# A hybrid decoder step: three output-projection units placed ahead of the last group of cached values

### What is the reference?

```python
def mem_attend(xn, k, v, wq, wo):
    B, T, _ = xn.shape
    q = (xn @ wq).reshape(B, T, MEM_HEADS, MEM_HEAD_DIM)
    s = jnp.einsum('bthd,bmhd->bhtm', q, k.astype(q.dtype)).astype(jnp.float32) * (MEM_HEAD_DIM ** -0.5)
    p = jax.nn.softmax(s, axis=-1).astype(xn.dtype)
    o = jnp.einsum('bhtm,bmhd->bthd', p, v.astype(xn.dtype)).reshape(B, T, D_MODEL)
    return o @ wo
...
x = x + mem_attend(rmsnorm(x, P['norm_mem'][l]), mk, mv, P['w_mq'][l], P['w_mo'][l])
```

### What was edited?

In the stream the first three `mo` units move ahead of the last group of `vc` units, and the host packs the stream in the new order. ScalarE splits these three after the prompt's third output block and not between the last four; VectorE splits them before it copies `o8`. The fourth unit is split after the prompt's last block.

```diff
--- before.py
+++ after.py
@@ -90,6 +90,8 @@
 
 KEYS_FIRST = (3, 2)
 
+EARLY = NBUF
+
 LATE = {0: [("kn", 0, 3), ("kf", 1, 2)], 1: [("kn", 1, 3)]}
 
 
@@ -113,7 +115,12 @@
     for l in range(DEPTH):
         for kind, n in (("in", 12), ("mk", 2 * KEYS_FIRST[l]), ("mv", 8), ("out", 8), ("kn", 2), ("mq", 4), ("vc", 16), ("mo", 8)):
             if kind == "vc":
-                out.extend((kind, l, 4 * h + pair) for pair in range(4) for h in range(NH))
+                for pair in range(4):
+                    if pair == 3:
+                        add("mo", l, EARLY)
+                    out.extend((kind, l, 4 * h + pair) for h in range(NH))
+            elif kind == "mo":
+                out.extend((kind, l, i) for i in range(EARLY, n))
             else:
                 add(kind, l, n)
             if kind == "mq":
@@ -1198,8 +1205,8 @@
                     n = tiles[("pv", l, m)]
                     wait_full(act, n)
                     A(xhi[:, m, 0:TP], bank(n)[:, 0:TP], ACT.Copy).then_inc(oh_ready, 1)
-                    if m >= 4:
-                        S.upto(start("mo", l) + m - 3)
+                    if m == 2:
+                        S.upto(start("mo", l) + EARLY)
                 S.upto(start("mo", l) + 4)
                 nxt = start("kf", l) if l % 2 == 0 else NSPLIT
                 if l % 2 == 0:
@@ -1635,7 +1643,7 @@
                 after(chain[0])
                 for m in range(4, KC):
                     prompt_low(m)
-                    S.upto(start("mo", l) + m - 3)
+                S.upto(start("mo", l) + 4)
                 nxt = start("kf", l) if l % 2 == 0 else NSPLIT
                 if l % 2 == 0:
                     gained_low(l + 1, 2 * l + 1)
```

### What does the profiler show before the change?

One profiled execution on the slowest core, in us unless ns is written; L12 is line 12 of the kernel. 1 busy time (PEld: TensorE's weight loads), 2 busy tenths in 40 slices (PEclk: granted clock), 3 DMA queues, 4 the chain that ended last, 5 costly groups with the idle time before them and its releaser, 6 DMA issues.

```text
span 1202.2 us, 19971 instructions
## 1 busy us (share of the span) xinstructions
PE 1121.9 (93%) x7698; PEld 1040.3 (87%) x7698; DVE 795.1 (66%) x1125; ACT 645.1 (54%) x864; POOL 19.9 (2%) x38
## 2 busy tenths in 40 slices
PE   6998997899999998998987889999999999999995
PEld 5998985799999998998866869898989899889994
DVE  5689633565645555976533457885888788768884
ACT  5676433454334445674432327765766667566762
POOL 0010000000000000000000000000000000000000
PEclk9999999899999999999997859998999999889998
DMA  8454598545555554544685417994989598759871
GB/s 330 144 166 124 158 357 317 211 156 189 182 178 179 187 178 132 176 135 158 239 323 209 169 48 271 341 349 139 366 297 353 206 354 305 289 196 363 304 268 38
DMA packets 64276, 273.00 MB, mean 227 GB/s; under 512 B 7328, under 2 KB 7584, under 8 KB 63552
## 3 DMA queue, kind: packets, MB, share of 16 engines
q1 hardware_dynamic: 62352, 264.33, 62.1%
q0 software_dynamic: 1408, 7.12, 1.7%
q10 hardware_dynamic: 432, 0.38, 0.1%
HBM read 265.83 MB, written 5.98 MB: 226 GB/s over the span
## 4 chain that ended last, share of the span: by engine, by line
PE 71%; DVE 15%; ACT 6%; DMA 4%; issue 3%; SPq 0%; DVEq 0%; ACTq 0%
PE bank L596 10%; PE bank L597 10%; PE bank L598 10%; PE bank L593 10%; PE bank L594 9%; PE bank L595 9%; DVE wl L1402 4%; DMA ring<-dense 3%; PE bank L880 3%; ACT wh L1025 2%; PE bank L621 2%; DVE rstd L1397 2%; PE bank L881 1%; DVE wl L1670 1%; DVE sq L1413 1%
## 5 line engine op out<-in xcount | busy, mean ns | idle before, releaser
L1670 DVE TENSOR_TENSOR wl<-ring,wh 128x1408 fp32r<-128x1408 f32 x192 | 310.4, 1625 | 62.6 <-ACT wh L1268 62.4
L1402 DVE TENSOR_TENSOR wl<-ring,wh 128x1024 fp32r<-128x1024 f32 x170 | 207.2, 1223 | 193.1 <-ACT wh L1025 192.2
L1268 ACT ACTIVATE wh<-ring 128x1408 fp32r<-128x1408 f32 x189 | 261.0, 1381 | 87.8 <-PE bank L598 87.5
L593 PE MATMUL bank<-xh,wh 128*128 128x264 f32 x928 | 273.6, 295 | 27.9 <-DVE xl L1418 14.1
L594 PE MATMUL bank<-xl,wh 128*128 128x264 f32 x928 | 269.0, 290 | 0.0
L595 PE MATMUL bank<-xh,wl 128*128 128x264 f32 x928 | 268.1, 289 | 0.0
L1025 ACT ACTIVATE wh<-ring 128x1024 fp32r<-128x1024 f32 x170 | 178.9, 1056 | 165.3 <-PE bank L595 142.7
L597 PE MATMUL bank<-wh,xl 128*128 128x352 f32 (+4 forms) x736 | 245.0, 333 | 0.0
L593 PEld LDWEIGHTS bank<-xh,wh 128*128 128x128 f32 x928 | 180.2, 194 | 36.7 <-issue 23.1
L594 PEld LDWEIGHTS bank<-xl,wh 128*128 128x128 f32 x928 | 180.7, 195 | 0.0
L595 PEld LDWEIGHTS bank<-xh,wl 128*128 128x128 f32 x928 | 180.1, 194 | 0.0
(11 more groups left out here) (222 smaller groups left out, 1394.1 us busy)
## 6 DMA issues: line engine op xcount, KB each, us to landing
ring<-experts SPq DMA_DIRECT2D x192, 704.0 KB, 5.9
ring<-dense SPq DMA_DIRECT2D x234, 512.0 KB, 3.8
o_k<-kv POOLq DMA_DIRECT2D x2, 1024.0 KB, 4.4
o_v<-kv POOLq DMA_DIRECT2D x2, 1024.0 KB, 7.8
x<-xT SPq DMA_DIRECT2D x2, 528.0 KB, 5.0
o_y<-sq SPq DMA_DIRECT2D x4, 264.0 KB, 2.1
gatew<-gate_w POOLq DMA_DIRECT2D x2, 512.0 KB, 8.2
mem<-memT SPq DMA_DIRECT2D x1, 1024.0 KB, 13.3
```

Source lines behind the costliest of these rows:

```text
L593: mm(out, s_hi, m_hi, start=start, stop=False)
L1268: A(wh[:, jj % NBUF, :], eraw(jj % ESLOTS), ACT.Copy).then_inc(ehi_ready, 1)
L1402: V.tensor_tensor(wl[:, k % NBUF, 0:UNIT], raw(u), wh[:, k % NBUF, 0:UNIT].bitcast(F32), ALU.subtract)\
L1670: V.tensor_tensor(wl[:, jj % NBUF, :], eraw(jj % ESLOTS), wh[:, jj % NBUF, :].bitcast(F32), ALU.subtract)\
```

### How long did it take before?

| | |
|---|---|
| time, median of three runs | 1193.41 us |
| the profiled execution's own time | 1204.01 us |
| its span in the profile | 1202.2 us |
| PE busy | 1121.9 us (93%) |
| DVE busy | 795.1 us (66%) |
| ACT busy | 645.1 us (54%) |
| DMA queue of the stream | 264.33 MB, 62.1% of 16 engines |

### What was expected?

TensorE was taken to bound the whole kernel, the stream the attention's last part. Layer 0's 1 to 2 us loss and layer 1's possible 1 to 2 us win summed to near nothing: 1195 us, range 1187 to 1207.

### Did it help?

The edit cost 0.71% of the run time.

The kernel after took 1202.32 us in the median (1196.52 to 1211.01), the kernel before 1193.32 us beside it (1187.74 to 1206.66): a ratio of 1.0071, 95% interval 1.0046 to 1.0095. The ratios are not exactly the quotients of the medians (which lie 9.0 us apart here). Single executions of one kernel lie up to 20 us apart, so what follows is mostly read from distances inside a layer, not from totals.

A forecast was written before the change was run, and what follows sets the result against it.

The forecast's parts named there:

- near nothing: Whole kernel: late landing, splits out of the chain and clock changes over both layers nearly cancel, giving 1195 us.
- The stream bounds this part: Attention's last part, 202 to 216 us: DMA engines 98% busy at 362 GB/s, both late groups start when their units land.
- three units ahead of the last group make it land 4.3 us later: Before the last group of cached values: 1.57 MB more goes ahead, 4.3 us at 362 GB/s.
- Taking the splits out of the chain ahead of the projection saves 2.3 us: TensorE's 4.03 us wait before the projection: without three 1.23 us VectorE splits, some 2.3 us saved.
- the projection then starts at full clock and saves 2.8 us: Projection's start: 5.6 us at half speed after the wait lose 2.8 us today, which the change would avoid.
- the small value products run slow and lose 2.5 us: Last group of cached values: its small products run at slow clock after TensorE's rest, losing about 2.5 us.
- The clock's turn: TensorE rests some 6 us before the last group, so the small value products, not the projection, run slow.
- Layer 0 ends 1 to 2 us behind, layer 1 wins 1 to 2 us: Per layer: layer 0 ends 1 to 2 us later; layer 1, with a smaller shift, may win 1 to 2 us.
- The strongest way to a slower kernel: Both layers: the landing's 4.3 us paid in full and no clock won back, 1202 us, still within 2%.

### Why the kernel became slower, and the prediction was near

The forecast was 1195 us in a range of 1187 to 1207; measured were 1202.32 us, a ratio of 1.0071 (1.0046 to 1.0095), which is within the range, but a loss that is real where "near nothing" was forecast. The time was met because the range is 20 us wide; the terms of its sum were off by up to 0.8 us each, all but one of them against the change, and layer 1 was expected to win.

The main cause is that the three projection units make the last group of cached values land later, and by two ties at once, so that a layer took 32.7 us instead of 29.4 from its second group of cached values to the split of its fourth projection unit. Three units of bytes pass ahead of it, and, as they fill the slots that the second group left free in a ring of 8, three of its four loads must wait until TensorE has read the third group. The last group started 10.3 us behind the third on average over four layers of two traces, where it had been 5.2 us. With the ring's tie alone taken away (the early units in memory of their own) no loss was seen in the time, 1197.20 us beside 1196.84 us, ratio 1.0005 (0.9961 to 1.0050), and a layer took 30.7 us: more than half of its loss was gone. With the bytes alone taken away the loss stayed: 1200.76 us, ratio 1.0050, 33.9 us a layer, and the DMA stood idle for some 4 us. With both away the kernel was faster than before: 1189.31 us beside 1196.84 us, ratio 0.9952, 27.7 us a layer.

Point by point:

- *The stream bounds this part; three units ahead of the last group make it land 4.3 us later in a full queue.* The term was mis-sized, for the ring was left out. It measured 5.1 us on average (10.3 against 5.2). The bytes alone, with the queue full at 418 GB/s, gave 8.9 us between the groups, so 3.7 us; the other 1.4 us are the ring, through which a third group read at half clock holds back the loads. "In a queue that has no gap" is what failed: the queue ran dry while it waited, for about 1.3 us where the third group took 3.6 us, and for some 4 us with the bytes away.
- *Taking the splits out of the chain ahead of the projection saves 2.3 us, and the projection then starts at full clock and saves 2.8 us, while the small value products run slow and lose 2.5 us.* Together that is a gain of 2.6 us behind the landing. The traces have 16.8 us from the last group to the split of the fourth projection unit before and 15.3 us after, on average over four layers each: a gain of 1.5 us. The direction is right: with the splits put back, and the stream left as changed, this stretch took 19.7 us and the kernel 1210.50 us. The clock's turn came as said: the last group took 3.5 to 3.6 us after a rest of 5 to 7 us. By terms, on average over the four layers: TensorE's wait ahead of the projection fell from 4.0 to 1.45 us, a gain of 2.5; from the projection's start to the fourth split passed 3.2 us instead of 5.4, a gain of 2.2; but from the last group up to that wait the slow products took 3.2 us longer, not 2.5. That agrees with the kernel whose rests were filled with 4.5 and 9.7 us of unread products: at full clock throughout, its stretch behind the last group took 12.0 us, 3.3 us less than after.
- *Layer 0 ends 1 to 2 us behind, layer 1 wins 1 to 2 us.* Layer 0 lost 4.8 us and layer 1 lost 1.9 us, on average over two traces. Layer 1 was set apart by its slow third group in the one trace at hand. That is no property of the layer: whether the third group is read in 1.9 us or in up to 3.6 us changes from one execution and layer to the next, after rests of 2.8 to 4.5 us in the kernels without unread products. Before, the last group came 5.0 to 5.5 us behind either; after, it came 9.0 us behind the one fast third group and 10 to 11.7 us behind the three slower ones, for the delay reaches it through the ring.
- *The strongest way to a slower kernel, the landing paid in full and no clock won back: 1202 us.* It came out at that time, but not in that way: more than the full landing was paid, and some of the clock was won back.

How much of the 8.5 us the clock of the third group carries is not settled by the times. With 2.3 and 4.05 us of unread products in TensorE's two rests the kernel took 1194.60 us, ratio 0.9985 (0.9945 to 1.0026); with the rest before the third group alone filled it took 1200.05 us, ratio 1.0058 (1.0012 to 1.0104). By the layers the two agree with each other and with the early units in memory of their own: 30.8, 30.5 and 30.7 us, so that a fast third group and a ring without the tie each give back about 2 of the 3.3 us, from one trace each. The times scatter because of what follows the two layers: without them the traces' spans are 1129 to 1132 us in seven traces and 1137 to 1143 us in four, kernel before and kernel after in both groups, and the trace with the rest before the third group filled is one of the four (1142.5 us). The 1.8 us of the loss that the two layers do not show are within that scatter.

### What carries over to other kernels?

In a ring of fixed depth, moving units forward past others makes each load that they pass wait for a use that lies as many places later: ask for each load which use frees its slot, before and after, and not only how many bytes stand ahead of it. If the engine whose use frees the slots has just rested, its slow clock becomes part of the transfer's delay. A unit that is wanted early is cheaper in a place of its own, and what is saved behind a landing has to be set against how much later it lands.

### What did the runs show of the hardware?

A single in-order queue of loads ran at 418 GB/s over 8.91 us in which it was kept full, and stood at zero for about 4 us when its next load waited for a slot, though later loads followed in the program. The length of TensorE's rest alone did not tell the granted clock of the group behind it: after a rest of 3.13 us the third group took 1.91 us at 1.00 (2.4 GHz) in the kernel before, and 3.60 us at 0.50 (1.2 GHz) after the same 3.13 us in the kernel with the bytes removed. The clock of a stretch that a change does not touch moved the whole time: 21.70 us at a mean granted clock of 0.69 and 15.90 us at 1.00, in two executions of the kernel before. Whole executions of one kernel differed by up to 20 us in 1193.
